# Another number of weight units on the way, and the output turned by transposes beside the root

### What is the reference?

```python
def rmsnorm(x, g):
    xf = x.astype(jnp.float32)
    r = xf * lax.rsqrt(jnp.mean(xf * xf, axis=-1, keepdims=True) + EPS)
    return (r * g.astype(jnp.float32)).astype(x.dtype)
...
        x = x + merged @ w_out[l]
        h2 = rmsnorm(x, norm_ffn[l])
        up = causal_dwconv(h2 @ w_up[l], conv_w[l], conv_b[l])
        gate, val = jnp.split(up, 2, axis=-1)
        x = x + (jax.nn.silu(gate) * val) @ w_down[l]
    return rmsnorm(x, norm_final)
```

### What does the change do?

The number of units on the way is six for the units from the fifth gate unit G4 up to UP2g (before: six only from GLU0 on, three from G4 to GLU0), three from UP2g to UP20g (before: three up to UP12g, then four), and six for the last eleven, as before.

At the end, VectorE scales the identity by the rows' sums of squares instead of by the inverse root, and one product with a matrix of ones brings the 64 sums to all partitions, as a row of 64. The root is computed on that row, [128, 64]. The eight pieces of the output are turned by transposes into banks 5 and 6; ScalarE copies them from there and multiplies by the gain; VectorE multiplies by the row of inverse roots. TensorE has four products of ones ahead of the sum and two behind it, into bank 3, whose results nobody reads.

```diff
--- before.py
+++ after.py
@@ -74,8 +74,8 @@
 WIDE_AT = {name: n for n, name in enumerate(WIDE)}
 WRING = 3
 AHEAD = 3
-MANY = {n: 6 for n in range(INDEX["GLU0"], INDEX["UP2g"])}
-MANY |= {n: 4 for n in range(INDEX["UP12g"], INDEX["UP20g"])} | {n: 6 for n in range(INDEX["UP20g"], NU)}
+MANY = 6
+MANY_AT = set(range(INDEX["G4"], INDEX["UP2g"])) | set(range(INDEX["UP20g"], NU))
 
 WIDE_BANK = [0, 1, 2, 3, 5, 6, 7, 0]
 V_BANK = [1, 2]
@@ -87,6 +87,7 @@
 SCORE_BANK = [1, 2, 0]
 
 DN_BANK = 4
+FILL = 4
 
 GATE_BANK = [3, 4, 3, 4]
 
@@ -314,7 +315,8 @@
         ps_in, pre_in, gmix_in, cst_in, late_in, pos_in, mask_in = (sem(n) for n in (
             "ps_in", "pre_in", "gmix_in", "cst_in", "late_in", "pos_in", "mask_in"))
         x_in = [sem(f"x_in{i}") for i in range(4)]
-        dn_mm, fsq_ok, yf_ok, fd_ok, fin_mm = (sem(n) for n in ("dn_mm", "fsq_ok", "yf_ok", "fd_ok", "fin_mm"))
+        dn_mm, fsq_ok, yf_ok, fd_ok, fin_mm, tg_ok = (sem(n) for n in (
+            "dn_mm", "fsq_ok", "yf_ok", "fd_ok", "fin_mm", "tg_ok"))
         pwa_ok, gps, fb_ok, trans_ok, tab_ok, mul_ok, sin_ok, add_ok = (sem(n) for n in (
             "pwa_ok", "gps", "fb_ok", "trans_ok", "tab_ok", "mul_ok", "sin_ok", "add_ok"))
         w_hi, w_lo, w_done = sem("w_hi"), sem("w_lo"), sem("w_done")
@@ -403,7 +405,7 @@
                     if wait is not None:
                         sp.wait_ge(*wait)
                     if n >= AHEAD:
-                        before = place[n - MANY.get(n, AHEAD)]
+                        before = place[n - (MANY if n in MANY_AT else AHEAD)]
                         sp.wait_ge(w_in[before[0]], 16 * before[1])
                     sp.dma_start(slots[s][:], wst[n]).then_inc(w_in[s], 16)
 
@@ -755,7 +757,12 @@
             A.activation(sq2[:].rearrange("p a b -> p (a b)")[:, 0:512], psum(DN_BANK), ACT.Square,
                          accum_out=acc2[:, 1, 0:1]).then_inc(fsq_ok, 1)
             a.wait_ge(var2_ok, 2)
-            A.activation(nt[:, 1, 0:1], nt[:, 0, 0:1], ACT.Sqrt).then_inc(sd2_ok, 1)
+            A.activation(nt[:, 1, 0:OWN], nt[:, 0, 0:OWN], ACT.Sqrt).then_inc(sd2_ok, 1)
+            for o in range(KT):
+                if o % 4 == 0:
+                    a.wait_ge(fin_mm, o // 4 + 1)
+                A.activation(x1[:, o, 0:OWN], psum(5 + o // 4)[:, OWN * (o % 4):OWN * (o % 4) + OWN], ACT.Copy,
+                             scale=lt("gfin")[:, o:o + 1]).then_inc(tg_ok, 1)
 
         @block.tensor
         def _(pe):
@@ -1106,18 +1113,17 @@
             for k in DOWN[UPC // 2]:
                 down(k)
 
-            pe.wait_ge(fsq_ok, 1)
-            for to in range(2):
-                for part in range(2):
-                    ins = M.matmul(psum(7)[COLS[to], 0:1], c("ident")[:, COLS[part]], acc2[:, 1, 0:1],
-                                   start=(part == 0), stop=(part == 1))
-            ins.then_inc(ss2_mm, 1)
+            for i in range(FILL):
+                M.matmul(psum(3)[:, 0:P], ones[:], ones[:], start=True, stop=True)
+            pe.wait_ge(fd_ok, 2)
+            M.matmul(psum(7)[:, 0:OWN], ones[:], cvt[:, 0], start=True, stop=True).then_inc(ss2_mm, 1)
+            for i in range(FILL // 2):
+                M.matmul(psum(3)[:, 0:P], ones[:], ones[:], start=True, stop=True)
             pe.wait_ge(yf_ok, 1)
-            pe.wait_ge(fd_ok, 2)
             for o in range(KT):
                 half = COLS[o // 4]
-                ins = M.matmul(psum(5 + o // 4)[:, OWN * (o % 4):OWN * (o % 4) + OWN],
-                               mg[half, P * (o % 4):P * (o % 4) + P], cvt[half, 0], start=True, stop=True)
+                ins = M.transpose(psum(5 + o // 4)[:, OWN * (o % 4):OWN * (o % 4) + OWN],
+                                  mg[half, P * (o % 4):P * (o % 4) + P], c("ident")[half, half])
                 if o % 4 == 3:
                     ins.then_inc(fin_mm, 1)
 
@@ -1537,17 +1543,16 @@
             gated(UPC // 2 - 1)
 
             v.wait_ge(fsq_ok, 1)
+            for half in COLS:
+                V.tensor_scalar(cvt[half, 0], c("ident")[half, half], acc2[half, 1, 0:1], None, ALU.mult).then_inc(fd_ok, 1)
             V.tensor_copy(mg[:, 0:512], psum(DN_BANK)).then_inc(yf_ok, 1)
             v.wait_ge(ss2_mm, 2)
-            n_ = [nt[:, i, 0:1] for i in range(4)]
-            inverse_rms(n_[2], psum(7)[:, 0:1], n_[0], n_[1], n_[3], (var2_ok, 2), (sd2_ok, 2))
-            for half in COLS:
-                V.tensor_scalar(cvt[half, 0], c("ident")[half, half], n_[2][half], None, ALU.mult).then_inc(fd_ok, 1)
+            n_ = [nt[:, i, 0:OWN] for i in range(4)]
+            inverse_rms(n_[2], psum(7)[:, 0:OWN], n_[0], n_[1], n_[3], (var2_ok, 2), (sd2_ok, 2))
             for h in range(2):
-                v.wait_ge(fin_mm, h + 1)
-                V.tensor_tensor(xf[:, 4 * h:4 * h + 4], psum(5 + h)[:, 0:4 * OWN].rearrange("p (a b) -> p a b", a=4),
-                                lt("gfin")[:, 4 * h:4 * h + 4].unsqueeze(2).to_broadcast([P, 4, OWN]),
-                                ALU.mult).then_inc(fin_ok, 1)
+                v.wait_ge(tg_ok, 4 * h + 4)
+                V.tensor_tensor(xf[:, 4 * h:4 * h + 4], x1[:, 4 * h:4 * h + 4, 0:OWN],
+                                n_[2].unsqueeze(1).to_broadcast([P, 4, OWN]), ALU.mult).then_inc(fin_ok, 1)
 
 
 # ---- launch: eight cores; numpy lays the inputs out, nothing else
```

### What does the profiler show before the change?

How to read it: one execution, slowest core, us unless ns; L and a number is a source line. 1 busy time by engine, 2 the same in 40 slices (tenths; PEclk the granted TensorE clock), 3 DMA queues, 4 the chain that set the end, 5 groups by cost and what they waited for, 6 DMA issues and landing times.

```text
span 270.9 us, 9066 instructions; the slowest of 8 cores (263.7 to 270.9 us)
## 1 busy us (share of the span) xinstructions
PE 237.5 (88%) x3935; PEld 197.2 (73%) x3935; DVE 155.4 (57%) x413; ACT 92.2 (34%) x207; POOL 63.0 (23%) x119
## 2 busy tenths in 40 slices
PE   8999799999997897899999996879779789876864
PEld 8888588889987675776768786879658667665623
DVE  0656898999999669994423100335734446443522
ACT  2789619524951974132324242002000000000030
POOL 0017701408997000007999000000000000000000
PEclk9999999999999999999999997999959999999995
DMA  6996998999988899999987598887999999998001
GB/s 142 299 329 223 303 267 290 273 257 274 322 275 289 249 298 270 329 340 347 337 269 276 161 269 272 289 271 259 306 312 307 337 317 304 344 312 336 4 0 39
DMA packets 21914, 72.44 MB, mean 267 GB/s; under 512 B 2587, under 2 KB 5147, under 8 KB 21875
## 3 DMA queue, kind: packets, MB, share of 16 engines
q1 hardware_dynamic: 21587, 71.85, 82.4%
q10 hardware_dynamic: 288, 0.03, 0.1%
HBM read 70.54 MB, written 1.33 MB: 265 GB/s over the span
## 4 chain that ended last, share of the span: by engine, by line
PE 73%; issue 8%; ACT 5%; DMA 5%; POOL 4%; DVE 3%; SPq 1%; DVEq 0%; POOLq 0%
PE bank L1070 19%; PE bank L795 12%; PE bank L1086 7%; PE bank L986 5%; DMA x<-in_xT 5%; PE bank L767 4%; PE bank L765 4%; PE bank L978 4%; PE bank L766 4%; PE bank L826 3%; PE bank L994 3%; PE bank L873 1%; ACT ttab L687 1%; POOL x L474 1%; POOL x L155 1%
## 5 line engine op out<-in xcount | busy, mean ns | idle before, releaser
L1070 PEld LDWEIGHTS bank<-h,w 128*64 128x64 f32 x1408 | 46.3, 140 | 18.0 <-issue 17.2
L1070 PE MATMUL bank<-h,w 128*64 128x66 f32 x1408 | 47.0, 225 | 12.8 <-issue 12.1
L795 PEld LDWEIGHTS bank<-hn,w 128*64 128x64 f32 x640 | 20.4, 137 | 9.1 <-issue 8.7
L752 ACT ACTIVATE sl<-cv 128x128 f32<-128x128 f32 x11 | 3.4, 310 | 66.7 <-DVE cv L1532 66.7
L765 PE MATMUL bank<-hh,wh 128*128 128x512 f32 x64 | 25.6, 400 | 0.4 <-DVE hl L1152 0.4
L767 PE MATMUL bank<-hh,wl 128*128 128x512 f32 x64 | 25.0, 390 | 0.0
L766 PE MATMUL bank<-hl,wh 128*128 128x512 f32 x64 | 24.9, 389 | 0.0
L795 PE MATMUL bank<-hn,w 128*64 128x66 f32 x640 | 22.5, 223 | 1.5 <-issue 1.5
L1086 PE MATMUL bank<-w,gg 128*64 128x512 f32 x88 | 22.8, 632 | 1.1 <-DVE gg L1512 1.1
L1518 DVE TENSOR_TENSOR raw<-bank,nt 128x264 f32<-128x264 f32 x11 | 4.8, 432 | 32.8 <-PE bank L1070 32.7
L158 POOL TENSOR_TENSOR tmpg<-xo,mul 128x128 f32<-128x128 f32 x24 | 9.1, 406 | 37.3 <-DVE xo L1419 36.7
(11 more groups left out here) (253 smaller groups left out, 463.2 us busy)
## 6 DMA issues: line engine op xcount, KB each, us to landing
w<-in_wst SPq DMA_DIRECT2D x122, 512.0 KB, 6.9
x<-in_xT SPq DMA_DIRECT2D x4, 512.0 KB, 10.3
uo<-uo_scr SPq DMA_DIRECT2D x8, 156.0 KB, 7.4
pre<-in_pre SPq DMA_DIRECT2D x1, 1010.0 KB, 9.7
u_scr<-uraw SPq DMA_DIRECT2D x1, 880.0 KB, 6.0
uc<-u_scr SPq DMA_DIRECT2D x1, 880.0 KB, 10.8
mask<-in_mask SPq DMA_DIRECT2D x1, 528.0 KB
cst<-in_cst SPq DMA_DIRECT2D x1, 327.5 KB, 13.9
```

Of the source, the lines that this page charges most:

```text
L795: ins = M.matmul(out[cols, 0:NQ], w[:, first + k, cols], x_[:, step * k + at:step * k + at + NQ], start=(k == 0), stop=(k == n - 1), skip_ ...
L1070: ins = M.matmul(out[cols, 0:NQ], w[:, k, cols], x_[:, NQ * k:NQ * k + NQ], start=(k == 0), stop=(k == KT - 1), skip_group_check=True)
```

### How fast was the old version?

| what | before |
|---|---|
| median of 3 executions | 275.01 us (273.82 to 275.14) |
| profiled execution, time | 273.37 us |
| its span, slowest core | 270.9 us (cores: 263.7 to 270.9) |
| granted TensorE clock, mean, by core | 0.949 to 0.984 of full speed |
| TensorE matmul busy (PE) | 237.5 us, 88% |
| VectorE (DVE) / ScalarE (ACT) / GpSimd (POOL) busy | 155.4 / 92.2 / 63.0 us |
| bytes moved by DMA | 72.44 MB, mean 267 GB/s |
| chain that ended last, by engine | PE 73%, issue 8%, ACT 5%, DMA 5% |

### Faster or slower?

The edit saved 1.5% of the run time.

| what | before | after |
|---|---|---|
| median | 274.33 us (23 executions) | 271.56 us (23 executions) |
| ratio after to before | | 0.985, 95% interval 0.9821 to 0.9879 |
| stage of up and down units, mean of the cores | 74.9 us | 68.9 us |
| start of the squares to end of the last gain product, mean of the cores | 6.34 us | 5.00 us |
| last weight unit lands, mean of the cores | 249.6 us | 255.9 us |

The ratio compares the fast executions of both kernels alone and so does not follow from the medians; of 274.3 us it is 4.1 us less. A unit is one transfer of 512 KB of weights, and a record is one matmul or one weight load of TensorE. The stage runs from TensorE's 4,830th to its 7,790th record, which is the start of the up-projection and the start of the last four down units.

The account below looks back on a forecast made before the run. The prediction took weight loads to bound the up and down stage and a chain of small steps the end; 275.0 us less 1.5 for the end, loads at zero, gave 273.5 us, range 271.9 to 275.2.

Parts of the forecast that it names:

- The end: Chain behind the last down-projection: transposes beside the root, then eight copies and the last product; 1.5 us less, 1.0 at half clock.
- the filling products: At the end: they should hold the clock, so that the eight transposes take 1.0 us at most.
- What paces the stage: Up and down stage: the weights set the pace, with DMA engines busy 0.94 of the time from 240 to 250 us.
- The loads at zero: New numbers of units on the way, gates and UP12 to UP20: no effect, with 1 us of scatter to either side.
- A deeper queue moves no more bytes: Weight loads: with the engines busy at 0.94, more units on the way bring no more bytes; part of the zero.
- should still nearly fill: Between UP12 and UP20: three units on the way instead of four still nearly fill the DMA engines; part of the zero.
- The rival way: Stage waiting for weights: three on the way leave gaps, share falls 0.03, 2.7 us more, 276.2 us; slower by over 0.5%: 0.14.
- The gates: From the fifth gate: six units on the way instead of three, counted within the loads' zero, 1 us of scatter either side.

### Why was the prediction right for the end and wrong for the loads?

The prediction was 273.5 us, the 275.0 of before less 1.5 for the new end, with the loads at zero, and the measured ratio is 0.985 (0.9821 to 0.9879), 4.1 us less.

**The main cause.** TensorE's program comes in blocks of 256 instructions, 16 KB in one DMA packet, and that packet comes the later the more weights (units of 512 KB) are on the way. In the up and down stage TensorE stood at the borders of these blocks for 10.0 us (mean of the cores) in the kernel before, and for 3.1 us in the new one. With only the numbers of units on the way changed and the old end the kernel took 273.76 us against 277.74, ratio 0.9893 (0.9853 to 0.9934), which is 2.9 of the 4.1 us. Three on the way instead of four from the up unit UP12g to UP19v, and nothing else, brought the stalls from 10.0 to 3.9 us; with six instead of three or four on the way over the whole stage the kernel was slower, ratio 1.0189 (1.0052 to 1.0327). With 128 more instructions at the program's start the stalls stayed at the same counts of instructions, and so fell on other products: what TensorE stood for was its program and not a certain unit. Each stall of the stage ended 1.0 to 1.6 us after an instruction packet's end.

The stage became 6.0 us shorter, and not all of it reached the end. By the mean of the cores the new kernel is 2.5 us later at TensorE's 2,200th record, where six units are now on the way during the gates, 0.2 us slower from there to the up-projection, and 1.1 us slower in the last four down units, where the weights now come late; with 1.3 us less at the end, and 0.2 behind it, the spans are 3.7 us shorter (268.1 and 264.4).

**The end: right.** It was to take 1.5 us less: transposes that wait only for the copy, a root beside them, then eight copies with the gain and one last product. It took 1.34 less, from 6.34 to 5.00 us as the mean of the cores, both in the whole change and with the new end alone. The transposes took 0.47 us where at most 1.0 was forecast, the eight copies 1.75 where 2.0 was. The root was there 3.9 us after the squares began, some 0.4 later than forecast, and still ahead of the last copy. The clock stood at 2.4 GHz through the transposes on six cores, at 0.81 of it on two, and at 0.50 through the products they replace; that the filling products did it was not tried.

**What paces the stage: wrong.** "In the up and down stage the weights set the pace" is the step that failed. It was read from busy DMA engines (0.94 from 240 to 250 us on the slowest core; 0.80 as the mean of the cores) beside a TensorE with pauses. But the unit whose products TensorE resumed at 251.5 us had landed at 235.8, and the pauses lay in the middle of units in use. Busy DMA engines and a pausing TensorE were both true, and the link between them was the instruction packet and not the weights. The right reading lay open in the trace of the kernel before: the releaser of these pauses was "issue", 12.1 us on the up-projection line, and not a transfer.

**The loads at zero: wrong, by 2.9 us.** "A deeper queue moves no more bytes" speaks of bytes, and the term was sized by bytes alone. What a deeper queue changes here is how long anything else takes that comes in beside it. Nor did it quite hold about bytes: with six on the way over the whole stage the last unit landed 4.5 us earlier (245.1 and 249.6), and that kernel was the slower one. That three on the way "should still nearly fill" the engines was wrong too: their share from 185 to 250 us went from 0.94 to 0.90 as the mean of the cores (0.95 on core 0 before, 0.87 on core 7 of the new kernel), and the last unit landed 6.3 us later. It cost little, as the last four up units had landed 8 to 15 us ahead of their use in the kernel before. It is no longer free, though: 1.9 us of weight waits in the stage are new, and 5.0 with three on the way instead of four as the only change.

**The rival way: its condition came, its price did not.** A lower share of the DMA engines, by 0.03, was to cost 2.7 us over a stage of some 90 us. The share fell by 0.04 and the stage became 6.0 us shorter, since share and pace were not tied as that sum took them to be.

**The gates.** Six on the way from the fifth gate on was put at zero and by itself measured as zero: ratio 1.0001 (0.996 to 1.0043). In the traces it delays TensorE by some 2 us at 110 us, with pauses of 3.9 instead of 2.9 us up to there, and the new kernel has the same delay; so "zero" may hide a loss that the interval (up to 1.2 us) leaves room for in part. Why the rest does not show in the time is open.

The Trainium skill, page "Runtime: NRT & Kernel Launch", section "Instruction fetch mechanics", states that each engine refills its instruction memory in 16 KiB blocks of 256 instructions by DMA while it runs the current one, and that crossing a border is "mostly hidden". The traces agree on the block: 31 packets with 0.51 MB, and stalls a multiple of 256 instructions apart. They do not agree that it is mostly hidden: in one stage of the kernel before TensorE stood 10.0 us for it, at 55 of the 88 borders on the eight cores, and at 26 of 88 in the new kernel; with six on the way up to the last unit it was hidden at the last two borders of the stage on all eight cores, which lay 3 us or more behind that unit's landing.

What stays open: the trace shows a packet's transfer (about 1 us) and not when it was asked for. That it is asked for at the border before and then waits is inferred: from there to its start it took 0.2 us with no unit on the way, 2.5 with three, 3.5 with four and 4.4 with six (means of the eight cores over the same six borders, the 0.2 over one border). Where in the DMA system it waits is not shown. And the kernel with three on the way instead of four as the only change measured a larger gain (medians 272.38 and 279.27, four executions) than the kernel with all the new load numbers. The latter also has six on the way during the gates and was 1.1 us later at the 2,200th record (109.3 and 108.2), which may be part of it; that is not shown.

### What carries over to other kernels?

Where an engine with a long unrolled program pauses, the releaser is "issue", and the DMA queues are full, count its instructions up to each pause, waits on semaphores included: distances of a multiple of 256 mean that it waits for its program, and then fewer transfers on the way can be faster. Here the sum to beat was the run time of one block, 5.2 us: packet delay, transfer and the 1.4 us to the resumption stayed under it on the mean with three units on the way and not with four. Before a stage is called bound by loads, compare when the unit in use landed with when it was used. Choose the smallest number of loads on the way that still lands each in time: with three, waits of 1.9 us for weights came in here.

### What did the runs show of the hardware?

- A stall at a border of instruction blocks took up to 3.6 us in the kernel before, and up to 4.1 us with six units on the way from the fifth gate; in the kernel with six on the way from UP2g to the end no core stalled at the last two borders of the stage, where all weights had landed.
- TensorE resumed 1.0 to 1.6 us after the end of the instruction packet, at all 55 stalls of the stage in the kernel before.
- The next instruction packet started 0.2 us after a border with no unit on the way, 2.5 us with three, 3.5 us with four and 4.4 us with six (means of the eight cores).
- Weights in flight delay one another too: with three units of 512 KB on the way one landed some 5.5 us after its issue (UP2g to UP11v), with four some 6.7 (UP12g to DN14), with six some 9.4 (the sixteen units up to UP1v); means of the cores, kernel before.
- A lower clock cost less than it seems: in the new kernel's profiled execution core 5 ran this stage at a mean granted clock of 0.81, between the levels of 1.2 and 2.4 GHz, and took 71.2 us for it, with 0.8 us of stalls and no weight waits; core 7 at 1.00 took 70.2 us, with 4.2 us of stalls and 3.9 us of weight waits.
